# One reordering in the decode loop of a hybrid layer: VectorE's step of the recurrence ahead of the turning of the unit's keys

## The diff under test

In VectorE's program of the decode loop the call of the recurrence's step moves from behind `keys_turned(n)` (and behind the small operations that follow it) to a place ahead of it, and ahead of `remains` too. No operation is added or left out, and no other engine's program changes.

```diff
@@ -1978,6 +1978,8 @@
                 m, s = divmod(n, PER_SET)
                 if n == 2:
                     new_remains()
+                if 0 <= n - 1 - HG0 < HG_PHASES:
+                    hgrn(n - 1 - HG0)
                 if m and s == 3:
                     remains(m - 1)
                 if n >= 2:
@@ -1990,8 +1992,6 @@
                     keys_of_f(0)
                 if n == 3:
                     new_base()
-                if 0 <= n - 1 - HG0 < HG_PHASES:
-                    hgrn(n - 1 - HG0)
                 if m and s == 1:
                     losses(m - 1)
                 if n == PER_SET * NGRP + LAG - 1:
```

## What the kernel has to compute

```python
def sb_decode(q, k_new, v_new, k_past, v_past, bias):
    z_past = jnp.einsum('bqhd,bkhd->bhqk', q, k_past)
    z_new = jnp.einsum('bqhd,bkhd->bhqk', q, k_new)
    z = jnp.concatenate([z_past, z_new], axis=-1) * scale + bias[None, :, None, None]
    a = stick_breaking_weights(z, mask)
    return (jnp.einsum('bhqk,bkhd->bqhd', a[..., :P], v_past)
            + jnp.einsum('bhqk,bkhd->bqhd', a[..., P:], v_new))

def hgrn2_chunked(q, log_f, k, v, s0):
    def step(s, inp):
        qc, gc, kc, vc = inp
        g_cum = jnp.cumsum(gc, axis=2)
        g_last = g_cum[:, :, -1:, :]
        q_dec = qc * jnp.exp(g_cum)
        k_dec = kc * jnp.exp(-g_cum)
        scores = jnp.where(causal, jnp.einsum('bhtk,bhsk->bhts', q_dec, k_dec), 0.0)
        o = jnp.einsum('bhtk,bhkv->bhtv', q_dec, s) + jnp.einsum('bhts,bhsv->bhtv', scores, vc)
        s_new = (jnp.exp(g_last[:, :, 0, :])[..., None] * s
                 + jnp.einsum('bhsk,bhsv->bhkv', kc * jnp.exp(g_last - g_cum), vc))
        return s_new, o
    s_fin, o = lax.scan(step, s0, (to_chunks(q), to_chunks(log_f), to_chunks(k), to_chunks(v)))
```

## Baseline

| what | value |
|---|---|
| time, median of 3 (range) | 1418.94 us (1415.59 to 1421.77) |
| the profiled execution: its own time / its span | 1413.16 us / 1411.4 us |
| TensorE matmul busy | 1219.4 us (86%) |
| VectorE busy | 517.0 us (37%) |
| the transposes of the keys, L1926, 128 of them | 149.1 us |
| the chain that ended last, by engine | PE 71%, DVE 9%, DMA 8%, issue 7% |
| DMA | 396.08 MB, mean 281 GB/s |

### Its profile

The page is one execution under the profiler, slowest core; times in us unless marked ns, Lnnn a source line. Parts: engine busy times, 40 slices in busy tenths (PEclk is TensorE's granted clock), DMA queues, the critical chain, the costliest instruction groups (busy, mean ns, idle before and its releaser), DMA issues.

```text
span 1411.4 us, 22724 instructions
## 1 busy us (share of the span) xinstructions
PE 1219.4 (86%) x9500; PEld 750.5 (53%) x9500; DVE 517.0 (37%) x862; ACT 273.2 (19%) x438; POOL 159.4 (11%) x227
## 2 busy tenths in 40 slices
PE   7999999967889879999977999699878888888882
PEld 4787545746667657777765855443333333333330
DVE  2012475576566875564541333511100011011003
ACT  2122345411231233232230011101100000000000
POOL 4000000022211141111100000101100001101000
PEclk9999999985696789999987999799988999999887
DMA  6114200145688899999989540499999999999985
GB/s 246 60 60 128 104 1 0 60 155 186 222 309 287 294 348 381 377 355 377 355 304 343 227 191 37 166 407 426 426 426 427 426 427 427 426 425 426 428 353 200
DMA packets 100452, 396.08 MB, mean 281 GB/s; under 512 B 14146, under 2 KB 30674, under 8 KB 79872
## 3 DMA queue, kind: packets, MB, share of 16 engines
q1 hardware_dynamic: 81104, 313.42, 56.6%
q0 software_dynamic: 15200, 78.29, 14.7%
q10 hardware_dynamic: 4048, 2.93, 0.6%
HBM read 386.19 MB, written 16.27 MB: 285 GB/s over the span
## 4 chain that ended last, share of the span: by engine, by line
PE 71%; DVE 9%; DMA 8%; issue 7%; SPq 2%; ACT 2%; POOL 0%; DVEq 0%; POOLq 0%; ACTq 0%
PE ps L1255 17%; PE ps L750 9%; PE ps L1278 8%; PE ps L753 5%; PE ps L1082 4%; DVE arena L1926 4%; DMA arena<-in_cache_v 4%; PE ps L1142 4%; PE ps L889 3%; PE ps L1065 3%; SPq L414 2%; PE ps L923 2%; PE ps L1266 1%; PE ps L1241 1%; PE ps L812 1%
## 5 line engine op out<-in xcount | busy, mean ns | idle before, releaser
L1255 PE MATMUL ps<-arena 128*64 128x512 f32 x512 | 255.5, 657 | 67.4 <-issue 65.9
L1256 PE MATMUL ps<-arena 128*64 128x512 f32 x512 | 256.0, 658 | 0.0
L1255 PEld LDWEIGHTS ps<-arena 128*64 128x64 f32 x512 | 74.6, 152 | 214.0 <-issue 211.8
L1926 DVE STREAM_TRANSPOSE arena<-arena 128x1024 f32<-128x1024 f32 x128 | 149.1, 1214 | 0.3 <-DMA arena<-in_cache_k,arena 0.3
L607 POOL DMA_INDIRECT arena<-in_cache_k,arena x64 | 66.6, 1040 | 595.0 <-DVE arena L1926 307.6
L1065 PE MATMUL ps<-mixers,arena 128*128 128x272 f32 x512 | 130.6, 403 | 0.0
L750 PE MATMUL ps<-mixers,arena 128*128 128x272 f32 x512 | 121.0, 397 | 0.0
L889 PE MATMUL ps<-arena 128*32 128x128 f32 x2048 | 81.8, 310 | 36.4 <-DVE arena L1926 26.4
L750 PEld LDWEIGHTS ps<-mixers,arena 128*128 128x128 f32 x512 | 97.9, 192 | 20.8 <-issue 0.4
L1065 PEld LDWEIGHTS ps<-mixers,arena 128*128 128x128 f32 x512 | 94.2, 191 | 23.3 <-issue 6.7
L923 PE MATMUL ps<-arena 128*8 128x128 f32 x2048 | 77.2, 300 | 14.8 <-DMA arena<-in_cache_v 13.9
(11 more groups left out here) (357 smaller groups left out, 1448.5 us busy)
## 6 DMA issues: line engine op xcount, KB each, us to landing
arena<-in_cache_v SPq DMA_DIRECT2D x256, 256.0 KB, 7.5
arena<-in_w_gate_exp SPq DMA_DIRECT2D x32, 2048.0 KB, 32.4
arena<-in_w_up_exp SPq DMA_DIRECT2D x32, 2048.0 KB, 36.9
arena<-in_w_down_exp SPq DMA_DIRECT2D x22, 2048.0 KB, 37.7
mixers<-in_w_down_exp SPq DMA_DIRECT2D x10, 2048.0 KB, 37.4
arena<-in_w_in SPq DMA_DIRECT2D x7, 2048.0 KB
arena<-in_w_in SPq DMA_DIRECT2D x16, 512.0 KB
arena<-expert_outs SPq DMA_DIRECT2D x4, 1024.0 KB, 8.3
```

Of the source, the lines that this page charges most:

```text
L1255: mm(ps[0:BLK, 1 + u, :], own, wgv[w][:, k, :], start=k == 0, stop=k == KD - 1)
L1256: last = mm(ps[BLK:P, 1 + u, :], own, wuv[w][:, k, :], start=k == 0, stop=k == KD - 1)
L1926: v.transpose(out, keys_of(n)[:, 2 * half:2 * half + 2, :].rearrange("p j (b k) -> p j b k", k=32)).then_inc(S("keys_turned"), 1)
```

## On the chip

The edit cost 5.4% of the run time.

The changed kernel takes 1493.96 us (median of 4, 1489.21 to 1495.07) against 1417.26 us in the same comparison: 77 us more, a ratio of 1.0537 with a 95% interval of 1.0491 to 1.0584. The profiled execution has a span of 1492.9 us, 81.5 us more than the one before, a little more than the medians differ by.

The account below looks back on a forecast made before the run. Units 5 to 29 were taken as bound by a TensorE-VectorE loop. About 10 us for each of four groups (40 us) and 1.5 us for each of nine later units (13 us) gave 1471 us, range 1441 to 1503 us.

Parts of the forecast that it names:

- two terms: Units 5 to 29: 40 us for four groups of units, and 13 us for the nine later units.
- the turning joins the chain: Units 5 to 29: turning (2.36 us) and scores (1.06 or 1.93 us) come serially between TensorE's steps.
- behind the decays: In a group of four units, where TensorE already idled 1.73 us: turning and scores add about 3.4 us.
- behind the second pair of states: In a group of four, the unit after this pair: turning and scores add about 3.5 us.
- The four prompt groups: Four groups of four units in the recurrence: about 10 us more for each, 40 us together.
- the two bounds: Length of the group at 394.3 to 421.0 us: some 34 us at its clock, 46 us at the lower level.
- The nine late units: The nine later units of the recurrence: 1.5 us more for each, 13 us together.
- The serial chain: Each unit: TensorE's step, VectorE's step, turning (2.36 us), scores (1.06 or 1.93 us), TensorE's next step.
- nothing gives the time back: From 514 us on: DMA busy at a share of 1.00, rings hold three units only, so no recovery.
- The way to the other side: Recurrence's own loop holds some ten units; VectorE's step ahead of a 2.36 us turning gives about 1395 us; chance of faster 0.05.

## Looking back

### Why the prediction was right in direction and short on two terms

The prediction was 1471 us with a range of 1441 to 1503 us, from 40 us for the sixteen prompt units and 13 us for the nine late ones. The measured 1494 us lies in the range, 23 us above the likeliest case. Both terms were too small, the second by far, and the width of the range covers it.

**The main cause.** With VectorE's step first, the keys of a unit are turned only after TensorE's step of the unit before and VectorE's answer to it, so TensorE waits for turned keys: 72 us in the stretch of the recurrence, where it was 8 us. In the two profiled executions this stretch grew by 83 us. Of these, 53 us are idle time of TensorE (27 us before, 80 us after). The other 31 us are longer busy time for the same passes (154 us before, 185 us after), as the granted clock fell from 0.71 and 0.77 to 0.60 and 0.58.

The clock hangs on the idle time and can be bought back. With the order left as changed and TensorE's idle time filled with products that nobody reads, the clock stood at 1.00 and 0.93 and the kernel took 1446 us, 48 us less. These 48 us are not the clock's share of the 77 us: the kernel before did not run at full clock either, and the filled kernel's own passes took some 111 us, less than the 154 us of the kernel before. With the same products in both orders, and the clock high in both, the orders differ by 17.5 us. What the order would cost at that clock without the products is not shown.

**That the turning joins the chain: right.** One transpose of 1.2 us more in each unit cost 25.3 us in the changed order and 11.7 us in the order before, where part of it is covered. The prediction also named places for the added time in a group of four prompt units: behind the decays (VectorE's first step of a group) and behind the second pair of states (its third step). The trace shows waits of 4.88 and 2.56 us there, and a third of 1.97 us in the unit between, to which the prediction gave no time. The fourth unit's keys are still turned early.

**The four prompt groups: near, in part by luck.** The prediction put 10 us on each group of four units, 40 us; 49.1 us were measured. It worked from one group, 27 us long before, and took some 34 us if the clock stayed and 46 us at the lower level. That group came to 43.6 us at a clock of 0.57, so within the bounds. (With the idle time filled and the clock at 1.00 it took 34.4 us, but with the added products in it.)

| group | before, us | granted clock | after, us | granted clock |
|---|---|---|---|---|
| 1 | 34.2 | 0.60 | 44.7 | 0.58 |
| 2 | 31.7 | 0.73 | 43.2 | 0.64 |
| 3, the one worked from | 26.7 | 0.87 | 43.6 | 0.57 |
| 4 | 32.5 | 0.66 | 42.7 | 0.60 |

The step that was short is the choice between the two bounds: the clock went nearly all the way down, as no unit of a group but the fourth is left without a wait for its keys, and that group lost 16.9 us. The sum came near because the other three stood at a lower clock already and lost 10.2 to 11.5 us each, which the prediction did not look at.

**The nine late units: the step that failed.** The prediction gave them 1.5 us each, 13 us, a size for which it named no row. They cost 34.0 us in the changed kernel's trace, 3.8 us each, and with the step first in these nine units alone the kernel took 32.9 us more. TensorE waits for turned keys 29.6 us there, 4.4 us before. The serial chain that the prediction set up for every unit would have said as much: turning and scores, 2.36 us and 1.06 to 1.93 us in the kernel before, put on the chain nine times are 31 to 39 us, as an estimate. VectorE's busy share hides it, 47.6 of 56.4 us before: after, the same 47.9 us of work lie in 90.4 us. The chain that ended last shows the turns in two of the units (start, us, what; the shortest pieces, ScalarE's among them, are left out):

```profile
547.66 2.37 DVE arena L1926 x2
550.08 1.94 PE ps L889 x32
552.01 2.13 PE ps L1009 x4
...
556.30 2.38 DVE arena L1926 x2
558.72 1.94 PE ps L889 x32
561.60 2.03 PE ps L1009 x4
...
566.47 2.29 DVE arena L1926 x2
```

Turning (L1926), scores (L889), TensorE's step (L1009), then ScalarE and VectorE's step, and only then the next turning: 8.6 and 10.2 us from one turning to the next, with VectorE's next step unable to start before TensorE's is out. An engine that looked like the limit by its busy share stopped being it once its work came in turns with another's.

**That nothing gives the time back: right.** From the end of the recurrence to the last turning the loop takes 216 us against 214 us, at a DMA share of 0.98 against 1.00; the loads were not made ahead during the slow part, since a ring of three buffers holds them up: in the stretch of the recurrence GpSimd's issue of the key loads waited 225 us for turnings, 138 us before.

**The way to the other side did not come.** The prediction's case for a faster kernel was that VectorE's earlier step would free the recurrence's own loop. An earlier VectorE step could have helped only if TensorE's next step could start earlier for it. In TensorE's program the scores of the unit stand ahead of that step, and they wait for the turning either way.

On the clock, the Trainium skill ("TensorE: Matmul & The Clock Gate", section "HAM oscillation — how this bites in real kernels") tells of a kernel in which waits for loads between bursts of products bring the clock down again and again. The traces here agree, with waits for another engine instead of loads: 72 us of waits go with a granted clock of 0.60 and 0.58 in the two stretches, and filling them takes it to 1.00 and 0.93.

### What to carry to other kernels

When two engines answer each other once per iteration, the independent work of the iteration belongs ahead of the step that has to wait, so that it runs while the other engine is busy; put behind it, it joins the chain in every iteration, whatever the busy shares say. Size such a reordering by walking one iteration as a chain, not by adding to the busy time of the engine that seems to bound it. Then ask what the new waits do to TensorE's clock: here slower passes were 31 of the 83 us by which the stretch grew.

### What the runs showed of the hardware that was not expected

Work that nobody reads made the kernel faster: in the changed order, four products a unit (3.70 us in each unit) took 48 us off and two took 36 us off. The granted clock of the sixteen prompt units rose with them, from 0.60 to 0.81 with two and 1.00 with four, and at 1.00 the passes that stand on the chain took 1.08 us instead of 1.93 us. In the order before, the same four products cost 11 us, although the clock rose there too (0.97 and 0.92 in the two stretches). In the changed kernel all 20 passes of scores behind a wait for keys, of 1.96 to 5.87 us, ran at the lower level, 1.93 to 1.94 us each.
